# A last gather in two halves, outputs by PSUM bank and a root that reads PSUM, in an eight-core transformer layer

## The chip, the cores and the metric

The kernel runs on the 8 cores of one Trainium2 chip; every core works on its own 64 of the 512 tokens, and none exchanges data with another. The metric is the device time of the slowest core in microseconds, lower is better. All data is float32.

## The reference

One layer over x (512 tokens, 2048 channels): a mixer (a gated half and a pooled half, projected together), cross-attention into 256 memory tokens, and a retrieval of single-neuron experts. What matters here is the last part and the final norm:

```python
def peer_experts(n, idx, gates, u_table, v_table):          # 8 heads x 16 experts for each token
    ue = jnp.take(u_table, ib, axis=0)
    a = jax.nn.gelu(jnp.einsum('td,thkd->thk', xb, ue), approximate=False) * gb
    ve = jnp.take(v_table, ib, axis=0)
    return jnp.einsum('thk,thkd->td', a, ve)
...
h = h + peer_experts(n, idx, gates, peer_u[l], peer_v[l])
return rmsnorm(h, g_final)        # h * rsqrt(mean(h * h) + 1e-6) * g_final, over the 2048 channels
```

So each token gathers 128 rows of 8192 bytes from each of two tables of 16384 rows, takes a dot product with the u rows, and adds up the v rows with the resulting coefficients.

## The kernel before

**Stages.** Nine projections stream 120 weight units (1 MB each) through the core on SP's DMA queue (q1). Then come the experts: 64 tiles of u rows and 64 tiles of v rows, each tile one indirect DMA of 128 rows (partition p holds one expert row of token p mod 64), issued by POOL (queue q0) in `gather`, in a fixed order n = 0 to 127. Eleven slots of 8 KB a partition hold the tiles (SLOTS = 11), so gather n waits until tile n - 11 has been used.

**The v side.** DVE adds the first 8 v tiles itself (OWN = 8). PE does the other 56: for each tile four matmuls (L1357, each seen as two records) multiply the 128 rows with `foldc` (128 x 64, the coefficients on a folded identity), and add the product into two PSUM banks `ps_g[0]` and `ps_g[1]`. Each bank is 128 x 512: its partitions 0 to 63 (s = 0) and 64 to 127 (s = 1) hold different columns of the same tokens. In the kernel before, column block c = 2 * s + b lies in bank b, partition half s. The residual h is already in the banks. `v_idx` holds the row numbers of the v tiles, made by DVE in `roles` (L856) once for tiles 0 to 31 and once for 32 to 63; a row that is not needed gets a number over the table's end and is skipped (so some tiles move fewer than 128 rows).

**The end.** After the last tile `fin_ps` tells of each bank. ACT squares each bank with a sum over its columns into `fsum` (L578); DVE multiplies each bank with the gain `gfin` into `res` (L1040), behind ACT's square by its wait on `fsq_ok`. PE adds up the four quarters of the squares for each token (`fold_m`, L1367). DVE turns that into a mean plus epsilon (L600), ACT takes the root (L580), DVE the reciprocal (L604). DVE scales bank 0 and ACT bank 1 (L1046, L583). Then SP stores the partitions 0 to 63 of both banks (columns 0 to 1023 of the output) and ACT partitions 64 to 127 (columns 1024 to 2047), each as 64 rows of 4096 bytes, and each after both scalings:

```python
sp.dma_start(out[:, 0:2 * COLS], res[0:TOK].rearrange("p b n -> p (b n)")).then_inc(o_st, 16)
...
act.dma_start(out[:, 2 * COLS:4 * COLS], res[TOK:P].rearrange("p b n -> p (b n)")).then_inc(o_st1, 16)
```

SP's other loads are the constants (cst), x_fm, sguw, bands, poolw, memf and keyf, 128 partitions each, and two of a single row, sgub and g_row.

Of the kernel before, what the change touches and what calls it, by code (L numbers as in the profile page):

```python
# [6 lines left out]
U32 = mybir.dt.uint32  # L7
# [5 lines left out]
P = 128  # L13
D = 2048
# [74 lines left out]
def hybrid_block(nc, wts, x_win, mem_f, const, sgu_w, sgu_b, band, pool_w, keys, g_fin, peer_u, peer_v, out):  # L89
# [102 lines left out]
    own, both, other, below, twin, kept = [by_use(name) for name in ("own", "both", "other", "below", "twin", "kept")]  # L192
    token, expert, dropped, gone, second = [by_use(name) for name in ("token", "expert", "dropped", "gone", "second")]
    token_u, v_idx = by_use("token_u", U32), by_use("v_idx", U32)
    ab = by_use("ab", F32, (2,))
    paired = by_use("paired")
    at_group = at("at_group", [P, HALF, TOPK], F32, r_op)
# [34 lines left out]
    with ctx:  # L232
# [7 lines left out]
        def sem(name):  # L240
# [36 lines left out]
            sem("ob1_ok"), sem("cb_ok"), sem("cb_used"), sem("cd_ok"), sem("cd_used"), sem("c2_ps"), sem("c2_ok"))  # L277
        fin_ps, fsq_ok, fss_ps, fg_ok, od_ok, oa_ok, o_st, o_st1 = (
            sem("fin_ps"), sem("fsq_ok"), sem("fss_ps"), sem("fg_ok"), sem("od_ok"), sem("oa_ok"), sem("o_st"), sem("o_st1"))
        chain = sem("chain")  # L280

        block = ctx.enter_context(nc.Block())
# [13 lines left out]
        @block.sync  # L296
        def _(sp):
            def load_unit(u):
                if u >= RAW:
                    sp.wait_ge(unit_done, u - RAW + 1)  # L300
                sp.dma_start(w_raw[:, u % RAW].rearrange("p k n -> p (k n)"), wts[u]).then_inc(w_landed[u % RAW], 16)

            sp.dma_start(cst[:, 0:C_FOLD], const[:, 0:C_FOLD]).then_inc(cst_in, 16)
            sp.dma_start(x_fm[:, :, :], x_win).then_inc(x_in, 16)
            for u in range(N_UNITS):
                load_unit(u)
                if u == 8:
                    sp.dma_start(sguw[:, :, :], sgu_w).then_inc(mix_in, 16)
                    sp.dma_start(sgub[0:1, :, :], sgu_b[0:1]).then_inc(mix_in, 16)
                    sp.dma_start(bands[:, :, :], band).then_inc(mix_in, 16)  # L310
                    sp.dma_start(poolw[:, :, :], pool_w).then_inc(mix_in, 16)
                if u == FIRST["out"] + 4:
                    sp.dma_start(memf[:, :, :], mem_f).then_inc(memf_in, 16)
                if u == FIRST["o"] + 8:

                    sp.wait_ge(sc_ps, 8)
                    sp.dma_start(keyf[:, :, :], keys).then_inc(key_in, 16)
            sp.wait_ge(unit_done, N_UNITS)
            sp.dma_start(g_row[:, :], g_fin).then_inc(gfin_in, 16)
            sp.wait_ge(od_ok, 1)  # L320
            sp.wait_ge(oa_ok, 1)
            sp.dma_start(out[:, 0:2 * COLS], res[0:TOK].rearrange("p b n -> p (b n)")).then_inc(o_st, 16)
            sp.wait_ge(o_st, 16)
            sp.wait_ge(o_st1, 16)


        @block.gpsimd
        def _(pool):
            def gather(n):
                j = n % TILES  # L330
                i, k = j // TOPK, j % TOPK
                if n < TILES:
                    pool.wait_ge(idx_ok, i + 1)
                else:
                    pool.wait_ge(vix_ok, j // HALF + 1)
                if n < ZSLOTS:

                    pool.wait_ge(unit_done, FIRST["o"])
                elif n < ZSLOTS + GRAW:

                    pool.wait_ge(unit_done, N_UNITS - RAW + n - ZSLOTS + 1)
                elif n < SLOTS:

                    pool.wait_ge(unit_done, N_UNITS)
                if n >= SLOTS:
                    done = n - SLOTS
                    if done < TILES:
                        pool.wait_ge(dot_ok, done + 1)
                    elif done < TILES + OWN:
                        pool.wait_ge(acc_ok, done - TILES + 1)  # L350
                    else:
                        pool.wait_ge(add_ok, done - TILES - OWN + 1)
                if n < TILES:
                    pool.indirect_dma_start(slot[n % SLOTS], None, peer_u,  # L354
                                            bass.IndirectOffsetOnAxis(ap=idx[:, i, k:k + 1], axis=0)
                                            ).then_inc(rows_in[n % SLOTS], 16)
                else:

                    pool.indirect_dma_start(slot[n % SLOTS], None, peer_v,  # L359
                                            bass.IndirectOffsetOnAxis(ap=v_idx[:, j:j + 1], axis=0),  # L360
                                            bounds_check=NE - 1, oob_is_err=False).then_inc(rows_in[n % SLOTS], 16)

            pool.wait_ge(x_in, 16)
            for c in range(4):
                c4 = slice(4 * c, 4 * c + 4)
                pool.tensor_tensor(x_sq[:, c4], x_fm[:, c4], x_fm[:, c4], ALU.mult).then_inc(xsq_ok, 1)
            pool.tensor_copy(h[:, :, :], x_fm[:, :, TOK:WIN]).then_inc(h_init, 1)
            for n in range(2 * TILES):
                gather(n)
# [3 lines left out]
        def _(act):  # L373
# [202 lines left out]
            for b in range(2):  # L576
                act.wait_ge(fin_ps, b + 1)
                act.activation(out_sq[:, b], ps_g[b][:, :], ACT.Square, accum_out=fsum[:, b:b + 1]).then_inc(fsq_ok, 1)  # L578
            act.wait_ge(ms_ok, 6)
            act.activation(rst[:, R_FIN:R_FIN + 1], rst[:, R_FIN:R_FIN + 1], ACT.Sqrt).then_inc(rt_ok, 1)  # L580
            act.wait_ge(r_ok, 6)
            act.wait_ge(fg_ok, 2)
            act.activation(res[:, 1], res[:, 1], ACT.Copy, scale=rst[:, R_FIN:R_FIN + 1]).then_inc(oa_ok, 1)  # L583
            act.wait_ge(oa_ok, 1)
            act.wait_ge(od_ok, 1)
            act.dma_start(out[:, 2 * COLS:4 * COLS], res[TOK:P].rearrange("p b n -> p (b n)")).then_inc(o_st1, 16)


        @block.vector
        def _(dve):  # L590
# [246 lines left out]
            def roles(a):  # L837
# [15 lines left out]
                link(dve.tensor_tensor(ahead[:, :], ahead[:, :], own[:, u], ALU.subtract))  # L853
                dve.scalar_tensor_tensor(dropped[:, u], ahead[:, :], 0.5, paired[:, u], ALU.is_gt, ALU.mult)
                link(dve.scalar_tensor_tensor(kept[:, u], ahead[:, :], -0.5, paired[:, u], ALU.is_lt, ALU.mult))
                dve.scalar_tensor_tensor(v_idx[:, u], dropped[:, u], float(NE), expert[:, u], ALU.mult, ALU.add).then_inc(vix_ok, 1)  # L856

                link(dve.scalar_tensor_tensor(twin[:, u], token[:, u], 1.0, kept[:, u], ALU.add, ALU.mult))


            dve.memset(ones, 1.0).then_inc(fix_ok, 1)
            dve.memset(dup_m[0:TOK], 0.0).then_inc(dup_ok, 1)
            dve.wait_ge(cst_in, 16)
# [173 lines left out]
            for b in range(2):  # L1037

                dve.wait_ge(fsq_ok, b + 1)
                dve.tensor_tensor(res[:, b], ps_g[b][:, :], gfin[:, b], ALU.mult).then_inc(fg_ok, 1)  # L1040
            dve.wait_ge(fss_ps, 1)
            mean(rst[:, R_FIN:R_FIN + 1], ps_x[0][:, 0:1], D)
            inverse(6, rst[:, R_FIN:R_FIN + 1])
            dve.wait_ge(r_ok, 6)
            dve.wait_ge(fg_ok, 2)
# [4 lines left out]
        def _(pe):  # L1050
# [195 lines left out]
            pe.wait_ge(*folded(len(GROUPS) - 1 - FOLD0))  # L1246
            for b in range(2):
                for s in range(2):
                    c = 2 * s + b
                    ins = pe.matmul(ps_t[b][s * TOK:(s + 1) * TOK, :], ones[0:1, 0:TOK], g_row[0:1, c * COLS:(c + 1) * COLS],  # L1250
                                    start=True, stop=True)
                ins.then_inc(gfin_ps, 1)
# [2 lines left out]

            pe.wait_ge(y_ok, len(GROUPS))
            for k in range(KT):
                b, s = k // 4 % 2, k // 8
                pe.matmul(ps_g[b][s * TOK:(s + 1) * TOK, k % 4 * P:k % 4 * P + P], h[:, k], ident,
                          start=k % 4 == 0, stop=False)  # L1260

# [70 lines left out]
            for n in range(OWN, TILES):  # L1332
                i, k, m = n // TOPK, n % TOPK, TILES + n
                if k % FOUR == 0:
                    g = n // FOUR
                    if g in (6, 7):
                        gone_table(g - 4)
                    pe.wait_ge(fc_ok, g - OWN_SETS + 1)
                    if g not in (6, 7) and g + 2 < SETS:
                        second_lookups(g + 2)  # L1340
                    if g == 3:
                        pe.wait_ge(drops_ok, 2)
                        drop_sums()
                    if g == 5:
                        pe.wait_ge(acc_ok, OWN)
                        for b in range(2):
                            for s in range(2):
                                c = 2 * s + b
                                pe.matmul(ps_g[b][s * TOK:(s + 1) * TOK, :], fold_m, acc[:, c * COLS:(c + 1) * COLS], start=False, stop=False)
                if n == HALF - 2:  # L1350
                    for s in range(SETS // 2, SETS // 2 + 2):
                        second_lookups(s)
                pe.wait_ge(rows_in[m % SLOTS], 16 * (m // SLOTS + 1))
                for b in range(2):
                    for s in range(2):
                        c = 2 * s + b
                        ins = pe.matmul(ps_g[b][s * TOK:(s + 1) * TOK, :], foldc[:, i, k], slot[m % SLOTS][:, c * COLS:(c + 1) * COLS],  # L1357
                                        start=False, stop=n == TILES - 1)
                    if n == TILES - 1:
# [1 line left out]
                    elif b == 1:  # L1361
                        ins.then_inc(add_ok, 1)

            pe.wait_ge(fsq_ok, 2)
            for s in range(2):
                for b in range(2):
                    ins = pe.matmul(ps_x[0][s * TOK:(s + 1) * TOK, 0:1], fold_m, fsum[:, b:b + 1], start=b == 0, stop=b == 1)  # L1367
            ins.then_inc(fss_ps, 1)

# [87 lines left out]
```

## Time and profile before

| | us |
|---|---|
| median of 3 runs | 772.61 (772.3 to 773.9) |
| the profiled execution | 773.17 |
| its span on the slowest core (core 1) | 771.4 |
| spans of the eight cores | 766.1 to 771.4 |
| DMA, mean rate and bytes | 331 GB/s, 255.03 MB |
| PE / DVE / ACT / POOL busy | 589.0 / 343.3 / 159.0 / 213.1 |

The profile is of one execution, on its slowest core; the 1.8 us between span and time lie around it. PE is TensorE (PEld its weight loads), DVE VectorE, ACT ScalarE, POOL GpSimd, SP SyncE; a q behind the name is the engine's instruction queue, which issues DMAs. The DMA share is the mean busy share of the core's 16 DMA engines, so one engine alone at work shows 1/16 = 0.06.

### The profile page before, as it was taken

The page shows a single profiled execution, that of the slowest core. Times are in us where ns is not written, and L with a number is a line of the kernel's source. Part 1 is how long each engine was busy: PE and PEld are TensorE (multiplying, and loading weights), DVE is VectorE, ACT ScalarE, POOL GpSimd, SP SyncE. Part 2 cuts the span into 40 slices and gives each one's busy share as a digit, 9 for nine tenths or more (in the row PEclk, how much of TensorE's full clock was granted, in tenths as well). Part 3 has the DMA queues.
Part 4 walks back from the last instruction along what each step waited for, and adds up shares of the span by engine and source line. Part 5 has one row for each costly group of instructions (what it writes and reads, how often), then busy time and mean ns, then how long its engine had stood idle before and what let it go on. Part 6 is the DMA issues. An engine that isn't in the chain of part 4 may idle for free.

```text
span 771.4 us, 7626 instructions; the slowest of 8 cores (766.1 to 771.4 us)
## 1 busy us (share of the span) xinstructions
PE 589.0 (76%) x2778; PEld 307.2 (40%) x2778; DVE 343.3 (45%) x890; ACT 159.0 (21%) x423; POOL 213.1 (28%) x137
## 2 busy tenths in 40 slices
PE   3999979888899999987856656343361389999765
PEld 1544523333355654433323545242361353543211
DVE  3011010111012110012467999999999998343201
ACT  0110100012112011002201999510580000000001
POOL 3000000000000000000133558848286884444300
PEclk9999998999999999999986658655556579999999
DMA  8999999999999999999999999999999999999994
GB/s 259 337 344 347 325 333 339 343 348 329 339 338 343 347 333 338 340 345 341 333 335 338 344 330 341 337 336 342 341 339 338 321 331 328 339 345 317 343 336 141
DMA packets 36921, 255.03 MB, mean 331 GB/s; under 512 B 5556, under 2 KB 5812, under 8 KB 6069
## 3 DMA queue, kind: packets, MB, share of 16 engines
q1 hardware_dynamic: 18372, 131.86, 50.7%
q0 software_dynamic: 18432, 122.42, 46.9%
q8 instruction: 22, 0.36, 0.2%
q10 hardware_dynamic: 80, 0.26, 0.2%
q14 instruction: 15, 0.12, 0.0%
HBM read 265.81 MB, written 0.52 MB: 345 GB/s over the span
## 4 chain that ended last, share of the span: by engine, by line
PE 36%; DVE 26%; DMA 25%; issue 11%; ACT 0%; POOL 0%; SPq 0%; POOLq 0%; DVEq 0%
DMA w_raw<-weights 15%; DVE raw_slots L979 11%; PE ps_g L1091 9%; PE ps_g L1357 8%; PE ps_g L1077 7%; DMA raw_slots<-peer_v,v_idx 7%; DVE z_slot L979 4%; DMA raw_slots<-peer_u,idx 3%; PE ps_t L1101 2%; PE ps_x L1151 2%; PE ps_s L1131 2%; DVE ps_x L807 2%; DVE acc L1013 1%; DVE hgd_slot L979 1%; DVE ob_c L763 1%
## 5 line engine op out<-in xcount | busy, mean ns | idle before, releaser
L1091 PE MATMUL ps_g<-w_raw,op 128*64 128x512 f32 x512 | 126.2, 622 | 22.2 <-DMA w_raw<-weights 21.8
L354 POOL DMA_INDIRECT z_slot<-peer_u,idx x18 | 35.3, 1961 | 381.8 <-DVE idx L737 365.7
L979 DVE SCALAR_TENSOR_TENSOR raw_slots<-raw_slots,n 128x2048 f32<-128x2048 f32 x41 | 92.6, 2283 | 3.7 <-DMA raw_slots<-peer_u,idx 3.5
L354 POOL DMA_INDIRECT raw_slots<-peer_u,idx x41 | 75.1, 1831 | 23.5 <-DVE raw_slots L979 13.0
L1357 PE MATMUL ps_g<-raw_slots,foldc 128*64 128x512 f32 x288 | 67.0, 604 | 9.4 <-DMA raw_slots<-peer_v,v_idx 9.3
L1289 PE MATMUL ps_x<-use_tab,oat 128*128 128x128 f32 x128 | 31.0, 426 | 51.1 <-DVE ps_x L807 40.4
L1077 PE MATMUL ps_g<-w_raw,xg 128*128 128x512 f32 x128 | 58.1, 614 | 12.4 <-DMA w_raw<-weights 12.4
L1091 PEld LDWEIGHTS ps_g<-w_raw,op 128*64 128x64 f32 x512 | 34.3, 140 | 82.0 <-issue 56.1
L359 POOL DMA_INDIRECT raw_slots<-peer_v,v_idx x40 | 50.6, 1264 | 47.5 <-PE ps_g L1357 26.2
L1101 PEld LDWEIGHTS ps_t<-cst,ysb 128*128 128x128 f32 x304 | 37.6, 194 | 34.0 <-issue 31.6
L1091 PE MATMUL ps_g<-w_raw,hgd 128*64 128x512 f32 x128 | 35.7, 683 | 18.2 <-DMA w_raw<-weights 17.5
L1289 PEld LDWEIGHTS ps_x<-use_tab,oat 128*128 128x128 f32 x128 | 27.5, 321 | 54.4 <-DVE ps_x L807 43.4
L614 DVE TENSOR_TENSOR h<-h,ps_t 128x256 f32<-128x256 f32 x8 | 3.4, 421 | 100.2 <-PE ps_t L1101 100.2
L1101 PE MATMUL ps_t<-cst,ysb 128*128 128x64 f32 x304 | 42.9, 285 | 0.7 <-ACT ysb L397 0.7
L979 DVE SCALAR_TENSOR_TENSOR z_slot<-z_slot,n 128x2048 f32<-128x2048 f32 x18 | 40.8, 2284 | 5.6 <-DMA z_slot<-peer_u,idx 5.5
L397 ACT ACTIVATE ysb<-ps_g 128x512 f32<-128x512 f32 x20 | 11.9, 597 | 150.1 <-PE ps_g L1091 146.6
L1077 PEld LDWEIGHTS ps_g<-w_raw,xg 128*128 128x128 f32 x128 | 24.9, 197 | 42.4 <-issue 42.4
L1357 PEld LDWEIGHTS ps_g<-raw_slots,foldc 128*64 128x64 f32 x288 | 19.3, 138 | 50.6 <-issue 33.6
L578 ACT ACTIVATE out_sq<-ps_g 128x512 f32<-128x512 f32 x2 | 1.2, 597 | 158.4 <-PE ps_g L1357 158.4
L359 POOL DMA_INDIRECT z_slot<-peer_v,v_idx x18 | 27.8, 1544 | 18.2 <-PE ps_g L1357 11.9
L638 DVE TENSOR_TENSOR t_fm<-ps_t,cst 128x256 f32<-128x256 f32 x16 | 6.8, 425 | 57.1 <-PE ps_t L1101 57.1
L1271 PE MATMUL ps_t<-cst,oa 128*128 128x128 f32 x64 | 14.7, 355 | 21.8 <-ACT oa L525 21.8
(256 smaller groups left out, 808.9 us busy)
## 6 DMA issues: line engine op xcount, KB each, us to landing
w_raw<-weights SPq DMA_DIRECT2D x120, 1024.0 KB, 33.1
memf<-mem_f SPq DMA_DIRECT2D x1, 2048.0 KB, 36.5
x_fm<-x_win SPq DMA_DIRECT2D x1, 1024.0 KB, 7.8
poolw<-pool_w SPq DMA_DIRECT2D x1, 1024.0 KB
keyf<-keys SPq DMA_DIRECT2D x1, 1024.0 KB, 27.8
raw_slots<-peer_u,idx POOLq DMA_INDIRECT x41
raw_slots<-peer_v,v_idx POOLq DMA_INDIRECT x40
z_slot<-peer_u,idx POOLq DMA_INDIRECT x18
```

Source lines behind the costliest of these rows:

```text
L354: pool.indirect_dma_start(slot[n % SLOTS], None, peer_u, bass.IndirectOffsetOnAxis(ap=idx[:, i, k:k + 1], axis=0)).then_inc(rows_in[n % SL ...
L359: pool.indirect_dma_start(slot[n % SLOTS], None, peer_v, bass.IndirectOffsetOnAxis(ap=v_idx[:, j:j + 1], axis=0), bounds_check=NE - 1, oob ...
L807: dve.scalar_tensor_tensor(at_key, iota[:, :], ab[:, 1, n:n + 1], at_key, ALU.is_equal, ALU.mult, accum_out=both[:, n:n + 1]).then_inc(lk_ ...
L979: dve.scalar_tensor_tensor(rows, rows, 1.0, n3[:, :], ALU.mult, ALU.mult, accum_out=dots[:, i, k:k + 1]).then_inc(dot_ok, 1)
L1077: ins = pe.matmul(bank[:, :], xg[:, k], w, start=j == 0 and n == 0, stop=last and n == BLOCK - 1)
L1091: ins = pe.matmul(bank[half, :], a, w, start=j == 0 and n < 2, stop=last and n >= 2)
L1101: ins = pe.matmul(ps_t[e % 2][:, c * TOK:(c + 1) * TOK], ysb[:, e % 2, c * P:(c + 1) * P], fold_m, start=True, stop=True)
L1131: ins = pe.matmul(ps_s[:, M:2 * M], t_fm[:, k].rearrange("p a t -> p (a t)"), memf[:, k], start=k == 0, stop=k == KT - 1)
L1151: ins = pe.matmul(ps_x[(2 + c) % 3][:, n * P:(n + 1) * P], memt[:, m, k * P:(k + 1) * P], probT[:, p, m], start=m == 0, stop=m == MT - 1)
L1271: ins = pe.transpose(ps_t[s % 2][:, n % FOUR * P:n % FOUR * P + P], oa[:, n], ident)
L1289: ins = pe.matmul(ps_x[s % 2][:, n % FOUR * P:n % FOUR * P + P], oat[:, n], table, start=True, stop=True)
L1357: ins = pe.matmul(ps_g[b][s * TOK:(s + 1) * TOK, :], foldc[:, i, k], slot[m % SLOTS][:, c * COLS:(c + 1) * COLS], start=False, stop=n == T ...
```

## The change

- The last v tile (n = 127) is fetched by two indirect DMAs of 128 rows of 4096 bytes, the left half of the columns and then the right half, each with a semaphore of its own (`last_in`) and row numbers of its own (`v_half` = 2 * row + half), which DVE makes in `roles` ahead of the second `v_idx`.
- Column block c = 2 * b + s in place of 2 * s + b lies in bank b, partition half s, everywhere, so bank b holds the columns 1024 * b to 1024 * b + 1023. PE's matmuls of the last tile wait for the left half with bank 0 and for the right half with bank 1.
- PE's column sums for bank 0 wait for bank 0's squares alone and come before those of bank 1.
- ACT's root reads the sums from PSUM with scale 1 / 2048 and the epsilon (`fsum[:, 5:6]`, a memset) as its bias; DVE's mean is gone.
- SP stores bank 0 after DVE's scaling, ACT stores bank 1 after its own, each as 128 rows of 2048 bytes.

```diff
+    v_half = at("v_half", [P, 2], U32, region(32))
+        last_in = [sem(f"last_in{b}") for b in range(2)]
...
             sp.wait_ge(od_ok, 1)
-            sp.wait_ge(oa_ok, 1)
-            sp.dma_start(out[:, 0:2 * COLS], res[0:TOK].rearrange("p b n -> p (b n)")).then_inc(o_st, 16)
+            sp.dma_start(out[:, 0:2 * COLS].rearrange("t (s n) -> s t n", s=2), res[:, 0]).then_inc(o_st, 16)
...
+                elif n == 2 * TILES - 1:
+                    for b in range(2):
+                        pool.indirect_dma_start(slot[n % SLOTS][:, b * D // 2:(b + 1) * D // 2], None,
+                                                peer_v.rearrange("e (b n) -> (e b) n", b=2),
+                                                bass.IndirectOffsetOnAxis(ap=v_half[:, b:b + 1], axis=0),
+                                                bounds_check=2 * NE - 1, oob_is_err=False).then_inc(last_in[b], 16)
...
-            act.wait_ge(ms_ok, 6)
-            act.activation(rst[:, R_FIN:R_FIN + 1], rst[:, R_FIN:R_FIN + 1], ACT.Sqrt).then_inc(rt_ok, 1)
+            act.wait_ge(fss_ps, 1)
+            act.activation(rst[:, R_FIN:R_FIN + 1], ps_x[0][:, 0:1], ACT.Sqrt, bias=fsum[:, 5:6], scale=1.0 / D).then_inc(rt_ok, 1)
...
             act.wait_ge(oa_ok, 1)
-            act.wait_ge(od_ok, 1)
-            act.dma_start(out[:, 2 * COLS:4 * COLS], res[TOK:P].rearrange("p b n -> p (b n)")).then_inc(o_st1, 16)
+            act.dma_start(out[:, 2 * COLS:4 * COLS].rearrange("t (s n) -> s t n", s=2), res[:, 1]).then_inc(o_st1, 16)
...
+                if a:
+                    link(dve.scalar_tensor_tensor(drop_n[:, 0:1], dropped[:, TILES - 1:TILES], float(NE), expert[:, TILES - 1:TILES],
+                                                  ALU.mult, ALU.add))
+                    for b in range(2):
+                        dve.tensor_scalar(v_half[:, b:b + 1], drop_n[:, 0:1], 2.0, float(b), ALU.mult, ALU.add)
                 dve.scalar_tensor_tensor(v_idx[:, u], dropped[:, u], float(NE), expert[:, u], ALU.mult, ALU.add).then_inc(vix_ok, 1)
...
+            dve.memset(fsum[:, 5:6], EPS)
...
-            dve.wait_ge(fss_ps, 1)
-            mean(rst[:, R_FIN:R_FIN + 1], ps_x[0][:, 0:1], D)
             inverse(6, rst[:, R_FIN:R_FIN + 1])
...
-                    c = 2 * s + b
+                    c = 2 * b + s
...
-                b, s = k // 4 % 2, k // 8
+                b, s = k // 8, k // 4 % 2
...
-                pe.wait_ge(rows_in[m % SLOTS], 16 * (m // SLOTS + 1))
+                if n < TILES - 1:
+                    pe.wait_ge(rows_in[m % SLOTS], 16 * (m // SLOTS + 1))
                 for b in range(2):
+                    if n == TILES - 1:
+                        pe.wait_ge(last_in[b], 16)
...
-            pe.wait_ge(fsq_ok, 2)
-            for s in range(2):
-                for b in range(2):
+            for b in range(2):
+                pe.wait_ge(fsq_ok, b + 1)
+                for s in range(2):
                     ins = pe.matmul(ps_x[0][s * TOK:(s + 1) * TOK, 0:1], fold_m, fsum[:, b:b + 1], start=b == 0, stop=b == 1)
```

## Rows read from the trace of the kernel before

**Rows 1.** The chain that ended last, core 1: start, us, what.

```profile
705.89 25.18 DMA raw_slots<-peer_v,v_idx
...
733.91 28.53 DMA raw_slots<-peer_v,v_idx
```

**Rows 2.** Stretches: length, busy and count by engine, PE clock, DMA share, GB/s.

```profile
640.00:700.00 60.00, 60.00 (x324) 27.33 (x320) 30.75 (x135) 0.00 (x0) 26.40 (x26) 1.00 1.00 340
...
760.00:762.00 2.00, 1.94 (x8) 0.48 (x8) 0.00 (x0) 0.00 (x0) 0.00 (x0) 1.00 0.09 37
```

**Rows 3.** Timeline of the end: start, us, engine, line, operation, count [idle before <-releaser].

```profile
760.06 1.94 PE L1357 MATMUL ps_g<-raw_slots,foldc 128*64 128x512 f32 x8 [0.52 <-DMA raw_slots<-peer_v,v_idx]
...
762.48 1.94 PE L1357 MATMUL ps_g<-raw_slots,foldc 128*64 128x512 f32 x8 [0.48 <-DMA raw_slots<-peer_v,v_idx]
...
763.61 0.60 ACT L578 ACTIVATE out_sq<-ps_g 128x512 f32<-128x512 f32 x1 [158.26 <-PE ps_g L1357]
...
764.40 1.48 DVE L1040 TENSOR_TENSOR res<-ps_g,gfin 128x512 f32<-128x512 f32 x2 [30.62 <-ACT out_sq L578]
764.47 0.60 ACT L578 ACTIVATE out_sq<-ps_g 128x512 f32<-128x512 f32 x1 [0.17 <-PE ps_g L1357]
764.96 0.19 ACT L578 ACTIVATION_READ_ACCUMULATOR out_sq<-ps_g 128x1 f32 x1
...
765.21 0.41 PE L1367 MATMUL ps_x<-fsum,cst 128*64 128x1 f32 x8 [0.79 <-ACT out_sq L578]
765.80 0.15 DVE L600 TENSOR_SCALAR rst<-ps_x 128x1 f32<-128x1 f32 x1
765.98 0.20 ACT L580 ACTIVATE rst<-rst 128x1 f32<-128x1 f32 x1 [0.82 <-DVE rst L600]
766.21 0.16 DVE L604 RECIPROCAL rst<-rst 128x1 f32<-128x1 f32 x1 [0.27 <-ACT rst L580]
766.41 0.72 ACT L583 ACTIVATE res<-res,rst 128x512 f32<-128x512 f32 x1 [0.23 <-DVE rst L604]
766.41 0.49 DVE L1046 TENSOR_SCALAR res<-res,rst 128x512 f32<-128x512 f32 x1
767.16 0.58 ACTq L586 DMA_DIRECT2D out<-res  x1
767.23 0.55 SPq L322 DMA_DIRECT2D out<-res  x1
```

**Rows 4.** Stretches of the output transfers, with the columns of rows 2.

```profile
768.20:768.40 0.20, 0.00 (x0) 0.00 (x0) 0.00 (x0) 0.00 (x0) 0.00 (x0) 0.50 0.33 82
768.40:770.60 2.20, 0.00 (x0) 0.00 (x0) 0.00 (x0) 0.00 (x0) 0.00 (x0) 0.50 0.89 231
770.00:770.50 0.50, 0.00 (x0) 0.00 (x0) 0.00 (x0) 0.00 (x0) 0.00 (x0) 0.50 0.80 320
770.70:771.40 0.70, 0.00 (x0) 0.00 (x0) 0.00 (x0) 0.00 (x0) 0.00 (x0) 0.50 0.00 0
```

**Rows 5.** POOL's timeline at two gathers, and the v_idx instruction (duration min/median/max in ns).

```profile
657.87 0.99 POOL L359 DMA_INDIRECT raw_slots<-peer_v,v_idx  x1 [0.73 <-issue]
...
733.91 0.99 POOL L359 DMA_INDIRECT raw_slots<-peer_v,v_idx  x1 [2.10 <-PE ps_g L1357]
...
L856 DVE SCALAR_TENSOR_TENSOR v_idx<-dropped,expert x2: 191/192/192, 547.2 to 640.3; 128x32 uint32<-128x32 f32 x2
```

**Rows 6.** The page's DMA queues (packets, MB, share), and DMA issues by line.

```profile
q1 hardware_dynamic: 18372, 131.86, 50.7%
...
q10 hardware_dynamic: 80, 0.26, 0.2%
...
w_raw<-weights SPq DMA_DIRECT2D x120, 1024.0 KB, 33.1
...
sgub<-sgu_b SPq DMA_DIRECT2D x1, 2.0 KB
g_row<-g_fin SPq DMA_DIRECT2D x1, 8.0 KB
```

More of the change, by code:

```diff
@@ L1347, in _ @@
                             for s in range(2):
-                                c = 2 * s + b
+                                c = 2 * b + s
                                 pe.matmul(ps_g[b][s * TOK:(s + 1) * TOK, :], fold_m, acc[:, c * COLS:(c + 1) * COLS], start=False, stop=False)
@@ L1352, in _ @@
                         second_lookups(s)
-                pe.wait_ge(rows_in[m % SLOTS], 16 * (m // SLOTS + 1))
+                if n < TILES - 1:
+                    pe.wait_ge(rows_in[m % SLOTS], 16 * (m // SLOTS + 1))
                 for b in range(2):
+                    if n == TILES - 1:
+                        pe.wait_ge(last_in[b], 16)
                     for s in range(2):
-                        c = 2 * s + b
+                        c = 2 * b + s
                         ins = pe.matmul(ps_g[b][s * TOK:(s + 1) * TOK, :], foldc[:, i, k], slot[m % SLOTS][:, c * COLS:(c + 1) * COLS],
```

## The prediction

> **What bounds the kernel now.** I read the chain of waits first. Its last pieces are two long DMA stretches, a gather that is in flight for 25.18 us and then the last one for 28.53 us [rows 1]; the reader is to see that the last v gather is issued at 733.91 and lands at 762.44, so that it stands in a full queue. Then I read the stretches. From 640 to 700 the DMA engines are fully busy at 340 GB/s, and so is PE; from 760 to 762 only 9% of the 16 DMA engines work [rows 2]. The gathers thus end on a few late DMA engines, and the end of the kernel is: last landing, then a serial tail. The tail I read in the timeline, instruction by instruction: the last matmuls start at 762.48, the two output transfers are issued at 767.16 and 767.23 [rows 3], their data moves from about 768.3 to 770.6, and the span ends at 771.4 [rows 4]. That makes 4.7 us of compute, 1.2 us from issue to the first data, 2.3 us of output and 0.8 us of ending. The change touches these 9 us and hardly anything else.
>
> **The gather in two halves.** It adds one gather of 128 rows, and each row has 4096 bytes in place of 8192. What a row of half the size costs is not in the gathers of before, so I bound it. In the stretch from 770.0 to 770.5 only output rows of 4096 bytes move: 320 GB/s at a share of 0.80 is 25 GB/s for one busy DMA engine, or 0.164 us a row [rows 4]. From 760 to 762 only rows of 8192 bytes do: 37 GB/s at 0.09 is 25.7 GB/s, or 0.32 us a row [rows 2]. The extra row costs between nothing and 0.02 us, eight of them on each DMA engine up to 0.15 us; I take 0.1 us, so the tile lands at 762.55. Were a row's price fixed, it would be 8 x 0.32 = 2.6 us; the row of 4096 bytes speaks against that. The first half lands eight half rows earlier, 8 x 0.16 = 1.3 us, at about 761.25.
>
> POOL issues one more gather behind the one of 733.91, which took it 0.99 us [rows 5]. It still has over 25 us before the tile must land, and nothing follows it in POOL's queue. On DVE one scalar_tensor_tensor and two tensor_scalars on one column come ahead of the second v_idx, and that waits for them: 3 x 0.19 us at the price of the v_idx instruction [rows 5], some 0.5 us with their waits. The second v_idx was there at 640.5 and the first gather that uses it went at 657.87 [rows 5]: 17 us of cover. Behind it in DVE's queue are the folds for PE, and PE works from 640 to 700 without a gap [rows 2], 0.5 us later on DVE costs nothing there; without that cover it would cost its 0.5 us. The memset of the epsilon goes before the first load has landed.
>
> **PE's end.** PE works off the tile before the last from 760.06 for 1.94 us, to 762.00, and idles 0.48 us [rows 3]. The first half is there by then, so its matmuls run from 762.00 to 762.97 (half of 1.94), and the second half's, with the data there since 762.55, from 762.97 to 763.94, in place of 764.42. The split earns exactly the idle gap, 0.48 us, not the 0.97 of a half tile: PE itself is what comes next.
>
> **The norm.** ACT's second square follows at 763.99 (was 764.47) and its sum is there at 764.67. PE then has two of the four column sums left; the four took 0.41 us [rows 3], I give the two 0.3 us, from 764.73 to 765.03. The root now reads PSUM and needs no DVE step: 765.05 to 765.26 (0.20 us). Removed is the DVE mean of 0.15 us. But DVE's second product, from 764.71 for 0.69 us, still stands before the reciprocal, and in before the next small instruction could start 0.08 us ahead of its end (765.80 against 765.88) [rows 3]. The reciprocal thus goes at 765.33, and the two scalings start 0.20 us later, at 765.53 in place of 766.41: 0.88 us earlier in all. What is late next is DVE's product, no longer the root. ACT's scaling (0.72 us) lets its transfer be issued at 766.28; DVE's (0.49 us) lets SP issue at about 766.1, 1.1 us before its 767.23, because each queue now waits for its own bank alone.
>
> **The output transfers.** Before, each moved 64 rows of 4096 bytes, with the token outermost on both sides. After, each moves 128 rows of 2048 bytes. The SBUF side counts 128 partitions, but the DRAM side is (2, 64, 512) with the column half outermost. What does a DMA with an outermost count of 2 run on? The packets of before answer for other counts. Queue q1 moved 18372 packets [rows 6]. Its 120 weight loads and seven others (constants, x_fm, memf, keyf, poolw, sguw, bands) have 128 rows each, 16256; the output has 64, and the loads of sgub (2 KB) and g_row (8 KB) are one row each: 16322. Left are 2050 completion packets, 128 x 16 + 2: each of the 128 transfers of 64 or 128 rows completed on 16 DMA engines, and each of the two one-row transfers on one. ACT's q10 fits: 80 = 64 + 16 [rows 6]. So the number of DMA engines follows the outermost count up to 16. No transfer of before has the two sides differ, or a count of 2. The bounds are 16 DMA engines and one; the pattern puts 2 next to the one-row transfers, and I take two, the same two for both queues, since one queue alone has used all there are and nothing shows a second set.
>
> The Trainium skill says the same of such a case, on the page "DMA: Bandwidth & Descriptors", section "Why a DMA increments its semaphore by 16 and not by 1": a DMA runs on the largest number of DMA engines, up to 16, that divides the slowest dimension's count on both sides, and from SP or ACT these are the lowest-numbered. By that rule it is two here, and the same two for both queues; the one-row transfers agree, nothing of before shows 128 against 2. By this rule the sum is the forecast below, and without it rival 1 would stand.
>
> Each of the two then moves half of both outputs, 262144 bytes. At the 25 GB/s of a busy DMA engine [rows 4] that is 10.5 us. Best case: the 25.7 GB/s of [rows 2], 10.2 us. Worst case: the rate that one DMA engine had over all of the output of before, 231 GB/s / 16 = 14.4 GB/s [rows 4], 18.2 us. I take the first, as few DMA engines at work stand nearest to the late gathers, and add 0.3 us because the output of before began slowly (82 GB/s at a share of 0.33 in its first stretch).
>
> **The sum**, on core 1: SP issues at 766.1; first data 1.2 us later, 767.3; transfer 10.8, to 778.1; ending 0.75 as before, 778.85. Against 771.4 that is +7.5 us. On the profiled execution it makes 773.17 + 7.5 = 780.7; this execution was 0.56 us above the median of the runs, 772.61, so the forecast is **780.1 us**.
>
> **Rivals.**
> 1. *The output still spreads over 16 DMA engines.* For it: the SBUF side has 128 partitions, and every transfer of before with 64 or more rows spread. Against: the engine count followed the outermost count of the whole pattern, and the DRAM side's is now 2. Then first data at 767.3, 2.3 us plus eight extra rows at 0.02 us as before, to 769.75, end 770.5: 0.9 us less, 771.7 us. This is the case that is not slower, and it decides from seven DMA engines on: n of them take 21 / n us for both outputs, and with the data starting 1.0 us earlier the time is that of before at 2.3 + 1.0 us, n = 6.4.
> 2. *Two DMA engines for each queue, but not the same.* 131072 bytes each take 5.2 us; ACT's first data comes at 767.5, the last at 772.7, end 773.45: 2.1 us more, 774.7 us. Nothing in before shows a queue that shuns the other's DMA engines: q10 and q1 had 16 each.
> 3. *The halves don't come apart, or the small rows are dear.* Then the 0.48 us stay, and up to 2.6 us come on top: with the outputs on two DMA engines 780.6 to 783.2 us; this lies in the range.
> 4. *One DMA engine alone* would need 21 us for the output: about 790.6 us.
>
> **How the numbers follow.** Two shared DMA engines 0.86 (with rival 3 inside); 16 of them 0.09; two pairs 0.04; one 0.01. The range runs from the best case (10.2 us without the slow start: 0.6 less, 779.5, less 1.2 for the scatter of the runs, which spread over 1.6) to the worst (18.2 us: 7.4 more, 787.5): 778.3 to 787.5. It leaves out the 0.14 of the others and 0.05 beyond its ends. A measurement of this kernel tells 0.2%, 1.5 us, from no change. Slower: 0.91. Same (771.1 to 774.1): nearly all of rival 1, 0.07. Faster: 0.02, if rival 1 comes with more than 1.5 us gained.
>
> **What would show it.** In the profile after: PE's last eight matmul records start at about 762.0 with no gap before the last four; the reciprocal directly behind the second product; SP's issue before ACT's; q10 with 128 + 2 = 130 packets (144 would be rival 1); and a last stretch of some 10 us in which the DMA share is near 2/16 = 0.125 at 50 GB/s. A short last stretch at 200 GB/s or more makes the forecast wrong, whatever the other steps do.

## The result, and the profile after

The changed kernel takes 781.41 us (median of 6 runs) against 773.25 for the kernel before in the same comparison. Two of these six runs and one of the six of before fell in a slower state of the chip; the ratios and intervals of this document are of the other runs alone (medians here 780.66 and 772.61). The ratio is 1.0105, 95% interval 1.0093 to 1.0117, so the kernel is 1% slower, by some 8.1 us. The forecast was 780.1 us with a range of 778.3 to 787.5. The profiled execution took 781.38 us; its slowest core is now core 6 with a span of 779.6.

The page's DMA queues of the changed kernel (packets, MB, share):

```profile
q1 hardware_dynamic: 18422, 131.86, 50.0%
q0 software_dynamic: 18576, 122.42, 46.3%
...
q10 hardware_dynamic: 130, 0.26, 0.1%
```

They answer to [rows 6]. q10 has 130 packets, 128 rows and 2 completions, where it had 64 and 16. q1 has 18422: 16256 + 128 + 2 rows leave 2036, which is 127 x 16 + 2 (sgub and g_row) + 2 (the output). Both stores ran on two DMA engines. q0 has 144 packets more, the 128 + 16 of the additional gather.

The timeline of the end, core 6 (start, us, engine, line, operation, count, [idle before <-releaser]):

```profile
760.27 3.65 PE L1371 MATMUL ps_g<-raw_slots,foldc 128*64 128x512 f32 x16 [0.22 <-DMA raw_slots<-peer_v,v_idx]
...
763.12 0.60 ACT L586 ACTIVATE out_sq<-ps_g 128x512 f32<-128x512 f32 x1 [157.06 <-PE ps_g L1371]
...
763.86 0.28 PE L1381 MATMUL ps_x<-fsum,cst 128*64 128x1 f32 x4
763.91 1.48 DVE L1053 TENSOR_TENSOR res<-ps_g,gfin 128x512 f32<-128x512 f32 x2 [27.85 <-ACT out_sq L586]
763.98 0.60 ACT L586 ACTIVATE out_sq<-ps_g 128x512 f32<-128x512 f32 x1 [0.17 <-PE ps_g L1371]
...
764.72 0.28 PE L1381 MATMUL ps_x<-fsum,cst 128*64 128x1 f32 x4 [0.58 <-ACT out_sq L586]
765.05 0.26 ACT L588 ACTIVATE rst<-ps_x,fsum 128x1 f32<-128x1 f32 x1 [0.38 <-PE ps_x L1381]
765.34 0.16 DVE L611 RECIPROCAL rst<-rst 128x1 f32<-128x1 f32 x1
765.54 0.48 DVE L1057 TENSOR_SCALAR res<-res,rst 128x512 f32<-128x512 f32 x1
765.54 0.72 ACT L591 ACTIVATE res<-res,rst 128x512 f32<-128x512 f32 x1 [0.23 <-DVE rst L611]
766.05 0.65 SPq L323 DMA_DIRECT2D out<-res  x1
766.29 1.23 ACTq L593 DMA_DIRECT2D out<-res  x1
```

Against [rows 3]: the last two tiles are one block of 16 matmul records with no gap, the root waits for PE directly, and SP issues ahead of ACT. The reciprocal starts at 765.34, 0.03 us behind the root's end (765.05 + 0.26) and 0.05 us ahead of the end of DVE's second product (763.91 + 1.48 = 765.39). Both issues come about 1 us earlier than before by the clock; counted from the end of the last v row, which came 0.27 us later on this core than on core 1 before, SP's comes 1.4 us earlier and ACT's 1.1. Then the stretches of the output (length, five engines, PE clock, DMA share, GB/s):

```profile
767.20:770.50 3.30, 0.00 (x0) 0.00 (x0) 0.00 (x0) 0.00 (x0) 0.00 (x0) 0.50 0.13 32
770.50:776.70 6.20, 0.00 (x0) 0.00 (x0) 0.00 (x0) 0.00 (x0) 0.00 (x0) 0.50 0.13 51
776.70:778.80 2.10, 0.00 (x0) 0.00 (x0) 0.00 (x0) 0.00 (x0) 0.00 (x0) 0.50 0.13 49
778.80:779.60 0.80, 0.00 (x0) 0.00 (x0) 0.00 (x0) 0.00 (x0) 0.00 (x0) 0.50 0.00 0
```

In [rows 4] the share was 0.89 and the rate 231 GB/s for 2.2 us. Now the share stays at 0.13, two of sixteen, for 11.5 us, although two queues have work; the rate of 51 GB/s is 25.5 for each of the two.

### The profile page after: what moved, and what is told of

It reads as the page before. It is cut to its first block, busy times and chain, and to the rows that moved or that the text cites. A ratio compares the mean times of both kernels' runs of the same rounds, so it can differ in the third digit from the quotient of the medians.

```text
span 779.6 us, 7629 instructions; the slowest of 8 cores (773.5 to 779.6 us)
## 1 busy us (share of the span) xinstructions
PE 584.2 (75%) x2778; PEld 306.4 (39%) x2778; DVE 343.9 (44%) x893; ACT 159.0 (20%) x423; POOL 210.6 (27%) x138
## 3 DMA queue, kind: packets, MB, share of 16 engines
q1 hardware_dynamic: 18422, 131.86, 50.0%
## 4 chain that ended last, share of the span: by engine, by line
PE 37%; DMA 33%; DVE 26%; issue 1%; ACT 0%; SPq 0%; POOLq 0%; DVEq 0%
DMA w_raw<-weights 23%; DVE raw_slots L992 11%; PE ps_g L1102 10%; PE ps_g L1371 8%; PE ps_g L1088 7%; DMA raw_slots<-peer_v,v_idx 7%; DVE z_slot L992 4%; DMA raw_slots<-peer_u,idx 3%; PE ps_t L1112 2%; PE ps_x L1162 2%; PE ps_s L1142 2%; DVE ps_x L814 2%; DVE acc L1026 1%; DVE hgd_slot L992 1%; DVE ob_c L770 1%
## 5 line engine op out<-in xcount | busy, mean ns | idle before, releaser
L1102 PE MATMUL ps_g<-w_raw,op 128*64 128x512 f32 x512 | 123.6, 609 | 27.3 <-DMA w_raw<-weights 27.1
L355 POOL DMA_INDIRECT raw_slots<-peer_u,idx x41 | 72.8, 1776 | 28.5 <-DVE raw_slots L992 17.1
L1102 PE MATMUL ps_g<-w_raw,hgd 128*64 128x512 f32 x128 | 34.0, 653 | 17.3 <-DMA w_raw<-weights 17.3
L1371 PE MATMUL ps_g<-z_slot,foldc 128*64 128x512 f32 x120 | 27.9, 599 | 4.5 <-DMA z_slot<-peer_v,v_idx 4.5
## 6 DMA issues: line engine op xcount, KB each, us to landing
raw_slots<-peer_v,v_idx POOLq DMA_INDIRECT x39, 17.5
```

The source lines that it names most:

```text
L355: pool.indirect_dma_start(slot[n % SLOTS], None, peer_u, bass.IndirectOffsetOnAxis(ap=idx[:, i, k:k + 1], axis=0)).then_inc(rows_in[n % SL ...
L1102: ins = pe.matmul(bank[half, :], a, w, start=j == 0 and n < 2, stop=last and n >= 2)
```

## The experiments

The theory: the column half as the outermost count of the DRAM side (2 against 128 partitions) confines each store to two DMA engines, the same for both queues, and this costs some 9 us; the other parts gain about 1 us. The rivals: rows of 2048 bytes, or stores by bank, are slow in themselves; two queues hinder each other; part of the loss comes from the split gather or the root.

The times scatter by one to two us from run to run. Within one profile the cores differ because the last v row lands at another time on each (756.3 to 762.4 us in the changed kernel), while what follows is steady (17.2 to 17.4 us), so each profile was also read from there. This table is worked out from the traces' packet records; each number is the median of the eight cores, in us after the end of the last v row.

| kernel | first issue | first output data | last output data | end | ratio to before |
|---|---|---|---|---|---|
| before | 5.0 | 6.2 | 8.5 | 9.25 | |
| changed | 3.7 | 4.9 | 16.4 | 17.2 | 1.0105 |
| e1 / e10, four stores of 64 rows | 3.7 | 4.8 | 7.1 | 8.0 | 0.9995 / 0.9984 |
| e2, token first | 3.9 | 5.2 | 7.4 | 8.2 | 0.9985 |
| e3, stores by bank alone | 4.8 | 6.1 | 17.5 | 18.3 | 1.0115 |
| e4, one store, half outermost | 5.1 | 6.4 | 17.7 | 18.4 | 1.0108 |
| e5, four outermost | 5.1 | 6.4 | 14.6 | 15.3 | 1.0075 |
| e6, eight outermost | 5.1 | 6.5 | 10.7 | 11.5 | 1.0037 |
| e7, whole last gather | 4.7 | 5.9 | 8.2 | 9.0 | 1.0008 |
| e8, root as before | 4.3 | 5.6 | 7.8 | 8.6 | 1.0001 |
| e9, SP's store alone on two | 3.7 | 4.9 | 12.3 | 13.0 | 1.0042 |

### Four stores of 64 rows (e1)

```diff
-            sp.dma_start(out[:, 0:2 * COLS].rearrange("t (s n) -> s t n", s=2), res[:, 0]).then_inc(o_st, 16)
+            for s in range(2):
+                sp.dma_start(out[:, s * COLS:(s + 1) * COLS], res[s * TOK:(s + 1) * TOK, 0]).then_inc(o_st, 16)
...
-            act.dma_start(out[:, 2 * COLS:4 * COLS].rearrange("t (s n) -> s t n", s=2), res[:, 1]).then_inc(o_st1, 16)
+            for s in range(2):
+                act.dma_start(out[:, (2 + s) * COLS:(3 + s) * COLS], res[s * TOK:(s + 1) * TOK, 1]).then_inc(o_st1, 16)
```

> The changed kernel, but each bank goes out in two stores of 64 rows of 2048 bytes (partitions 0 to 63, then 64 to 127), so that both sides of each store count 64 outermost; all else is kept. Theory (the column half as the outermost count confines each store to two DMA engines): the data spreads over 16 DMA engines again, completion packets come 16 to a store (q10: 128 rows + 32 = 160 packets), the output's data takes 2.3 to 3 us in place of 11.4, and the time is 0.5 to 1.2 us below the kernel before: ratio 0.9985 to 0.9995. Rival (rows of 2048 bytes, or a store by bank, are what is slow): the rows and banks are the same, so the time stays 8 us above before, ratio 1.010.

Ratio 0.9995, interval 0.9976 to 1.0014; the medians, 770.93 against 772.14, would give 0.998. The queues on the page of this kernel, and the stretch of its output on core 2:

```profile
q1 hardware_dynamic: 18452, 131.86, 50.2%
q10 hardware_dynamic: 160, 0.26, 0.1%
```

```profile
768.80:771.20 2.40, 0.00 (x0) 0.00 (x0) 0.00 (x0) 0.00 (x0) 0.00 (x0) 0.50 0.84 219
```

The 160 packets are 128 rows and 2 x 16 completions. The same rows of 2048 bytes from the same banks leave at 219 GB/s and are gone in 2.2 us. The rival of the row size and of stores by bank falls, and all of the loss goes with this one edit.

### Token outermost (e2)

```diff
+            sp.wait_ge(oa_ok, 1)
-            sp.dma_start(out[:, 0:2 * COLS].rearrange("t (s n) -> s t n", s=2), res[:, 0]).then_inc(o_st, 16)
+            sp.dma_start(out.rearrange("t (b s n) -> s t b n", b=2, s=2)[0], res[0:TOK]).then_inc(o_st, 16)
...
+            act.wait_ge(od_ok, 1)
-            act.dma_start(out[:, 2 * COLS:4 * COLS].rearrange("t (s n) -> s t n", s=2), res[:, 1]).then_inc(o_st1, 16)
+            act.dma_start(out.rearrange("t (b s n) -> s t b n", b=2, s=2)[1], res[TOK:P]).then_inc(o_st1, 16)
```

> The changed kernel, but SP stores partitions 0 to 63 of both banks and ACT 64 to 127, each after both scalings as before; the token is outermost on both sides (64, 2, 512), 128 rows of 2048 bytes a store. Theory of the outermost count: 16 DMA engines, q10 with 128 + 16 = 144 packets, 0.4 to 1.0 us below before. Rival of the row size: 128 rows of 2048 bytes a store as in the changed kernel, so 8 us above before.

Ratio 0.9985, interval 0.9964 to 1.0005. q10 has 144 packets, 128 + 16. Its line and the output's stretch, core 6:

```profile
q10 hardware_dynamic: 144, 0.26, 0.2%
```

```profile
766.90:769.20 2.30, 0.00 (x0) 0.00 (x0) 0.00 (x0) 0.00 (x0) 0.00 (x0) 0.80 0.89 228
```

With the same number of stores, and 128 rows of 2048 bytes in each, the output takes 2.3 us in place of 11.5. This edit also gives each store 64 partitions of both banks in place of 128 of one; that 128 partitions are not the cause by themselves is seen with eight outermost (e6), where such a store takes 4.3 us.

### Stores by bank alone (e3), and one store of long rows (e4)

```diff
# e3, on the kernel before
-            sp.wait_ge(oa_ok, 1)
-            sp.dma_start(out[:, 0:2 * COLS], res[0:TOK].rearrange("p b n -> p (b n)")).then_inc(o_st, 16)
+            sp.dma_start(out.rearrange("t (s b n) -> b s t n", b=2, s=2)[0], res[:, 0]).then_inc(o_st, 16)
...
-            act.wait_ge(od_ok, 1)
-            act.dma_start(out[:, 2 * COLS:4 * COLS], res[TOK:P].rearrange("p b n -> p (b n)")).then_inc(o_st1, 16)
+            act.dma_start(out.rearrange("t (s b n) -> b s t n", b=2, s=2)[1], res[:, 1]).then_inc(o_st1, 16)
```

> The kernel before with the stores by bank alone (SP bank 0 after DVE's scaling, ACT bank 1 after its own, column half outermost, 128 rows of 2048 bytes); gather, column order, sums and root stay as before. Theory: the whole loss of the changed kernel and the gain it hides come apart: issues at about 767.0 and 767.2, the data on two DMA engines for 11.4 us, the end 9.0 us above before (ratio 1.0115), 0.8 us more than the changed kernel has. Rival (part of the loss comes from the split gather or the root): the time comes out clearly below the changed kernel's.

Ratio 1.0115, interval 1.0089 to 1.0141. The end comes 9.05 us later after the last v row than before (18.3 against 9.25), and 1.1 us later than in the changed kernel. So the change consists of a loss of 9.1 us and a gain of 1.1 us, where 0.8 had been expected.

```diff
# e4, on the kernel before; ACT's store is left out
-            sp.dma_start(out[:, 0:2 * COLS], res[0:TOK].rearrange("p b n -> p (b n)")).then_inc(o_st, 16)
+            sp.dma_start(out.rearrange("t (s n) -> s t n", s=2), res[:, :].rearrange("p b n -> p (b n)")).then_inc(o_st, 16)
```

> The kernel before, but with one store by SP in place of two: 128 rows of 4096 bytes, both scalings awaited, column half outermost on the DRAM side (2, 64, 1024). Theory: two DMA engines again, 64 rows of 4096 bytes each, 262144 bytes as in the changed kernel: 10 to 11.5 us of data, 8 to 9.5 us above before; bytes for each DMA engine decide, not the row size nor the number of queues. Rival (rows under 4096 bytes are slow, or two queues hinder each other on the same DMA engines): close to before, within 1 us.

Ratio 1.0108, interval 1.0081 to 1.0134. Its queue and its stretches, core 5:

```profile
q1 hardware_dynamic: 18422, 132.13, 49.7%
```

```profile
769.80:771.80 2.00, 0.00 (x0) 0.00 (x0) 0.00 (x0) 0.00 (x0) 0.00 (x0) 0.55 0.13 33
771.80:781.20 9.40, 0.00 (x0) 0.00 (x0) 0.00 (x0) 0.00 (x0) 0.00 (x0) 0.50 0.12 49
```

16258 + 128 rows leave 2036 completions, 127 x 16 + 2 + 2. One queue with rows of 4096 bytes takes 11.3 us for the same bytes on two DMA engines, two queues with rows of 2048 bytes take 11.5. Neither the row size nor the second queue matters there.

### Four and eight outermost (e5, e6)

```diff
# e5, on the kernel before; ACT's store is left out
+            sp.dma_start(out.rearrange("t (c n) -> c t n", c=4), res[:, :, :]).then_inc(o_st, 16)
# e6, likewise
+            sp.dma_start(out.rearrange("t (c n) -> c t n", c=8), res[:, :, :].rearrange("p b (q n) -> p (b q) n", q=2)).then_inc(o_st, 16)
```

> The kernel before with one SP store after both scalings (as in the store of 128 rows of 4096 bytes), but with four column quarters outermost on the DRAM side (4, 64, 512) against 128 partitions, 256 rows of 2048 bytes; the values land in other columns than they should. Theory (the outermost count of 4 gives four DMA engines): 131072 bytes each, 5.1 us at the measured 80 ns for 2048 bytes, and about 1 us of slow start: the data takes 6 to 6.5 us where two DMA engines took 11.3, the end is 4 to 4.5 us above before (ratio 1.005 to 1.006). Rival (a store whose two sides are cut differently always falls to two DMA engines): 9 to 10 us above before. Rival (it costs nothing from some count on): as before.

> The same with eight outermost on the DRAM side (8, 64, 256), 512 rows of 1024 bytes; the values land in other columns than they should. Theory: eight DMA engines, 65536 bytes each, 2.6 us by bytes and some more for rows of 1024 bytes, 3.5 to 4.5 us with the slow start: 1.5 to 2.5 us above before. Rival (fixed at two): 10 us above before or more, with the smaller rows.

Both leave the values in other columns of the output than they should, so they only time the transfer. The number of DMA engines came out as expected. q1 of e5, then of e6:

```profile
q1 hardware_dynamic: 18552, 132.13, 50.3%
```

```profile
q1 hardware_dynamic: 18812, 132.13, 50.5%
```

16258 + 256 rows leave 2038 = 127 x 16 + 2 + 4; in e6 it has 18812 packets, and 16258 + 512 rows leave 2042, eight for the output. The price of four did not come out: ratio 1.0075 (1.0058 to 1.0093), 8.2 us of data where 6 to 6.5 were expected. Its stretches, core 4:

```profile
768.60:770.10 1.50, 0.00 (x0) 0.00 (x0) 0.00 (x0) 0.00 (x0) 0.00 (x0) 0.50 0.23 52
770.10:775.10 5.00, 0.00 (x0) 0.00 (x0) 0.00 (x0) 0.00 (x0) 0.00 (x0) 0.50 0.24 72
775.10:776.80 1.70, 0.00 (x0) 0.00 (x0) 0.00 (x0) 0.00 (x0) 0.00 (x0) 0.50 0.13 49
```

It starts at 52 GB/s, as fast as two full DMA engines, and for the last 1.7 us only two of the four work; by the completion packets two ended after 6.5 us and two after 8.0. Why they part was not tried. e6 took 4.3 us of data (3.5 to 4.5 expected) and its end comes 2.2 us later than before's; its ratio of 1.0037 (1.0014 to 1.0059) fits. Over 16, 8, 4 and 2 DMA engines the output takes 2.3, 4.3, 8.2 and 11.3 to 11.5 us: the fewer engines, the longer, but not in exact proportion. The rows differ too (1024 bytes with eight, 2048 with four), and how much of the price is theirs was not tried.

### The whole last gather (e7) and the root as before (e8)

Both start from e2, which has the whole change and stores on 16 DMA engines, and take back one part each.

```diff
# e7: one gather for the last tile, no v_half
-                elif n == 2 * TILES - 1:
-                    for b in range(2):
-                        pool.indirect_dma_start(slot[n % SLOTS][:, b * D // 2:(b + 1) * D // 2], ...
...
-                    if n == TILES - 1:
-                        pe.wait_ge(last_in[b], 16)
# e8: mean on DVE, root in place, sums after both squares
-            act.activation(rst[:, R_FIN:R_FIN + 1], ps_x[0][:, 0:1], ACT.Sqrt, bias=fsum[:, 5:6], scale=1.0 / D).then_inc(rt_ok, 1)
+            act.activation(rst[:, R_FIN:R_FIN + 1], rst[:, R_FIN:R_FIN + 1], ACT.Sqrt).then_inc(rt_ok, 1)
```

> The kernel with token-first stores on 16 DMA engines and all of the change, but the last v tile in one gather again (no v_half, one wait). Theory: the split is worth the idle gap of PE, 0.45 to 0.5 us; without it the distance from the start of the last tile's matmuls to ACT's issue is 4.68 less the 0.4 us of the root, 4.3 us. Rival (the split earns nothing since PE is the bound): the same 3.9 us behind the landing as with the split. The time differs by less than a measurement tells.

The timeline of e7, core 0:

```profile
761.50 1.94 PE L1359 MATMUL ps_g<-raw_slots,foldc 128*64 128x512 f32 x8 [0.56 <-DMA raw_slots<-peer_v,v_idx]
763.93 1.94 PE L1359 MATMUL ps_g<-raw_slots,foldc 128*64 128x512 f32 x8 [0.49 <-DMA raw_slots<-peer_v,v_idx]
...
768.23 0.65 ACTq L588 DMA_DIRECT2D out<-res  x1
```

The distance from the last matmuls to the issue is 4.30 us, as expected. But the split is worth more than expected: measured from the last v row, the first issue goes from 3.90 us (e2) to 4.66 without it, 0.76 in place of 0.48. The idle gap explains 0.48. The block of 16 records above explains 0.23: it takes 3.65 us where two blocks take 2 x 1.94 = 3.88 us. The last 0.05 us are no gain: in e2 the last v row ends 2.12 us after PE starts on the tile before it, in e7 2.06 (medians of the cores). So the split earns about 0.7 us.

> The kernel with token-first stores and the split gather, but the mean on DVE, the root in place and the column sums after both squares, as before. Theory: the new root and sums are worth 0.4 us, since DVE's second product stands before the reciprocal; from ACT's second square to the two scalings it takes 1.94 us as before against 1.56. Rival (the root saves the whole DVE step and two semaphores): 0.6 us or more.

In e8 ACT's second square starts at 763.89 and the scalings at 765.83, 1.94 us; in e2 at 763.30 and 764.86, 1.56 us. The root and the early sums are worth 0.38 us, as expected, but not for the reason given. On every core of the changed kernel the reciprocal starts 0.03 us after the root's end, as it does in before and in e8, and 0.05 us ahead of the end of DVE's second product; before, an instruction of DVE started up to 0.08 us ahead of that end. So the root is still what comes last, by a few hundredths of a us: its activation takes 0.26 us with the sums from PSUM, 0.20 before. The ratios of e7 and e8, 1.0008 (0.9994 to 1.0023) and 1.0001 (0.9987 to 1.0014), can't tell such sizes; the traces can.

### SP's store alone on two (e9), and the four stores again (e10)

```diff
# e9: the changed kernel, ACT's store as in e1, SP's as it is
-            act.dma_start(out[:, 2 * COLS:4 * COLS].rearrange("t (s n) -> s t n", s=2), res[:, 1]).then_inc(o_st1, 16)
+            for s in range(2):
+                act.dma_start(out[:, (2 + s) * COLS:(3 + s) * COLS], res[s * TOK:(s + 1) * TOK, 1]).then_inc(o_st1, 16)
```

> The changed kernel, but only ACT's bank goes out in two stores of 64 rows (16 DMA engines); SP's bank keeps its store with the column half outermost (two DMA engines). Theory (both queues of the changed kernel load the same two DMA engines, and their bytes set the end): SP's store alone is 64 rows of 2048 bytes on each of the two, 5.1 us at 80 ns, plus eight to sixteen rows of ACT's on each (0.6 to 1.3 us) and the slow start of about 1.3 us: 7 to 7.7 us of data from SP's first row, the end 3.7 to 4.5 us below the changed kernel and 3.5 to 4.3 us above before (ratio 1.0045 to 1.0055). Rival (each queue has its own two DMA engines): then SP's store alone was as long in the changed kernel, and the time stays 8 us above before.

Ratio 1.0042, interval 1.0019 to 1.0065, with 7.1 to 7.6 us of data. Nearly half of the bytes taken off the two DMA engines takes 4.2 us off the end (17.2 to 13.0). Had each queue had a pair of its own, SP's store, which is left as it was, would take as long as in the changed kernel. So both queues had the same two, as the share of 0.13 with rows of both queues in it also says.

> The same kernel as with four stores of 64 rows, measured once more with five rounds, to see whether its shorter tail (about 1.2 us less from the last v row to the end in the profile) shows in the time. Theory: ratio 0.9975 to 0.9995. Rival (the time when the last v row lands scatters by more than that, or moves later with the change): 1.000 or above.

Ratio 0.9984, interval 0.9964 to 1.0003. Together with e1 the mean ratio of this kernel is 0.9990. In the profiles its end comes 1.25 us sooner after the last v row than before's (8.0 against 9.25, on every core within 0.3 us), which is 0.16%. That it is faster by that much fits all three comparisons of the kernels that keep both gains and store on 16 DMA engines (0.9995, 0.9984, 0.9985), but none of the three shows it alone, as each interval holds 1.

## Why the prediction was right, step by step

The time lies in the range, and the step that makes it, two shared DMA engines, was right. Some of the smaller terms were off, in both directions, so it is in part luck that the forecast of 780.1 us lies as near as 0.6 us to the 780.66.

- **Two shared DMA engines.** Right, and shown: 130 packets on q10, a share of 0.13, and e5 and e6 with four and eight. The completion packets of before showed an engine count that follows the outermost count, but only where both sides had the same; that the smaller one decides was a choice there, and the runs show it. The Trainium skill's page "DMA: Bandwidth & Descriptors", section "Why a DMA increments its semaphore by 16 and not by 1", has it that a DMA runs on the largest number of DMA engines, up to 16, that divides the count of the slowest dimension on both sides. The traces agree for 2, 4 and 8 against 128: 2, 4 and 8 completion packets. The section passes over dimensions of size 1, so the two one-row loads are less of a test of it than the prediction says.
- **Transfer time.** 10.8 us predicted, 11.5 measured. The steady rate was as taken (51 GB/s for two, against 2 x 25). Mis-sized was the slow start, put at 0.3 us: the first 3.3 us ran at 32 GB/s, which costs 3.3 x (1 - 32/51) = 1.2 us. This makes the 0.7 us between +7.5 us and the measured +8.2 in the span; a last v row about 0.2 us later than forecast and an issue 0.2 us sooner behind it cancel.
- **Issue and first data.** SP's issue predicted at 766.1, ACT's at 766.28, first data at 767.3 on core 1; 766.05, 766.29 and about 767.3 on core 6, whose last v row came 0.27 us later than core 1's before. The agreement of the clock times is in part luck: from the last v row (762.11 before, put 0.1 us later) SP's issue was forecast at 3.9 us and came at 3.7.
- **PE's end.** Right that PE itself comes next and that no gap is left; mis-sized at 0.97 us a bank. Behind another a bank takes 0.86 us (ACT's squares start at 763.12 and 763.98), and only the first one of a run takes longer. [Rows 3] had it already, inside the single tile: 763.61 and 764.47 are 0.86 apart, too. So the split earned about 0.7 us in place of 0.48.
- **The root.** 0.40 us predicted (0.88 less 0.48), 0.38 measured. The reason was wrong: the root was put at 0.20 us, so that DVE's product would come last; it took 0.26, and the reciprocal follows the root by 0.03 us, as before.
- **Small rows.** 0.1 us taken, at most 0.15 for eight extra rows. From PE's start on the tile before to the end of the last v row it is 2.07 us in before and 2.11 in the changed kernel (medians of the cores), so the halves cost some 0.05 us, and nothing like a row's fixed price.
- **DVE's and POOL's additions** stayed hidden: PE is busy for all 60 us of the stretch from 640 to 700, as in [rows 2], and the second v_idx at 640.4 still had 17 us before its first gather at 657.61.
- **The rivals.** The rival of 16 DMA engines (771.7 us) is what e1, e10 and e2 became when the stores were cut otherwise: 0.4 to 1.2 us below before by their ratios, 0.9 forecast, though none of these is clear of no change. From the last v row the end comes 1.25 us (e1, e10) and 1.05 us (e2) sooner than before.

## What to carry to other kernels

Before a store is cut in a new way, look at the outermost count of both sides. With 64 or 128 on both, the transfers here ran on all 16 DMA engines; with 2, 4 or 8 on the DRAM side, on 2, 4 or 8. A view such as "t (s n) -> s t n" with s = 2 puts a whole store on two, here at the kernel's end, where nothing hides it. The cure was to keep the tokens outermost (e2) or to store each half by itself (e1). No run here tried a load, or a small count on the SBUF side. In a profile, the packets of SP's or ACT's queue less its rows are its completion packets, and those tell how many DMA engines each transfer used. A gain of a few tenths of a us in a serial tail is best read in the trace from the last landing on, since the total scatters by more.

## What the runs showed of the hardware that was not expected

- A store on two DMA engines starts slowly (33 GB/s for the first 2 us in e4, 32 GB/s for 3.3 us in the changed kernel) and then runs at full rate. In the packet records a row of 2048 bytes takes 84 ns later on, but in the first 2 us of SP's store several take 200 to 440 ns; why was not tried. In the changed kernel the packet records have the first row of ACT's store at 770.58, 4.3 us after its issue at 766.29, while SP's rows had been moving since 767.33; and ACT's issue took 1.23 us in place of 0.58. What holds ACT's rows back was not tried.
- Four DMA engines of one store moved 72 GB/s together, 18 each, where two moved 25 each, and two of the four ended 1.5 us after the others.
- Two tiles' matmuls in one run take 3.65 us, in two runs 3.88: ACT's square of the bank that starts a run begins 1.13 us after the run's first matmul (762.48 to 763.61 in [rows 3]), and each further bank follows 0.86 us later.
